# Convolution carry and state copies moved to GpSimd, block 2's outputs spread over the last block

## The chip, the cores and the metric

The kernel runs on the 8 cores of one Trainium2 chip. Each core computes one of the 8 sequences of the batch, with the same program and without exchange. The metric is the time of the slowest core in device microseconds. A core has TensorE (matrix products, results in eight banks `ps0` to `ps7`), VectorE (DVE), ScalarE (ACT), GpSimd (POOL) and SyncE (SP), each with its own queue of instructions that it does strictly in order; semaphores tie them together.

## The reference

Two layers over 2048 positions of width 1024. Layer A is a gated MLP with mixing inside chunks of 128 positions. Layer B is a causal convolution of width 4 and a gated linear recurrence, which the change touches:

```python
    xb, g = jnp.split(h @ w_in, 2, axis=-1)
    xp = jnp.pad(xb, ((0, 0), (CONV_WIDTH - 1, 0), (0, 0)))
    xc = conv_b + conv_w[CONV_WIDTH - 1] * xp[:, CONV_WIDTH - 1:CONV_WIDTH - 1 + S]
    for k in range(CONV_WIDTH - 1):
        xc = xc + conv_w[k] * xp[:, k:k + S]
    ...
    r = jax.nn.sigmoid(... xh @ gate_a_w + gate_a_b)
    i = jax.nn.sigmoid(... xh @ gate_x_w + gate_x_b)
    log_a = -RG_C * r * jax.nn.softplus(-lam)
    a = jnp.exp(log_a)
    bterm = sqrt(-expm1(2.0 * log_a)) * (i * xc)
    _, hseq = lax.associative_scan(_linear_combine, (a, bterm), axis=1)
    y = hseq * jax.nn.silu(g)
    return y @ w_out
```

Each layer adds its result to x; a normalisation by rows stands ahead of each layer and at the end.

## The kernel before

The sequence is cut into four blocks of 512 positions (`NTB`). Layer B has 12 channel tiles of 128 (`NCB`), so there are 48 tiles m, tile m of block m // 12. Time is counted in slots, 40 to a stage (`SLOTS`). Stage s works on layer A of block s: 16 slots of `V` units, 16 of `U`, `G` and gating units, 8 of outputs. Layer B of block s - 1 is mixed into the same stage. Layer B of block 3 has nothing beside it: it runs alone from slot 160 on, one tile for a slot (`ALONE` = 36, `TAIL` = 161). Every engine walks over the same slots `g` and asks tables (`X_AT`, `RI_AT`, `SCAN_AT`, `Y_AT`, `OB_AT`, ...) which steps stand in this slot. The tables and the order of the calls in each engine's loop are thus the order of work; nothing is decided at run time.

A tile of layer B goes through these steps. TensorE computes `X` into a bank (L927): `ps0` for tiles below 36, `ps0` and `ps1` in turn after. ScalarE scales it by the last convolution weight and adds the bias for all 512 columns (L1172), and in blocks 0 to 2 saves the bank's last three columns in `halo` (L1178). VectorE overwrites the first three columns with bank x weight + `hc` (L1433, the three-column instruction); `hc` holds the bias and what the last block's end adds to these columns, and is made by `carry(tb)` once for a block. Then VectorE adds the other three weights, shifted, as taps t = 2, 1, 0 (L1441). A bf16 copy (ScalarE's L1222 in blocks 0 to 2, VectorE's cast L1456 in the last) feeds the two gate products R and I (L945, L947). ScalarE makes tanh and exponential, GpSimd squares (L798), ScalarE takes roots for pairs of tiles (groups of three in the last block, L1231), VectorE forms the gated input (L1462), GpSimd multiplies it by the root (L766), VectorE scans (L1499) and copies the scan's last column into `hstate` (L1504) for the next block. `G` (L935) goes through ScalarE's tanh and VectorE's L1468, and GpSimd makes y = scan x gate (L729).

The outputs of layer B of a block are eight units of 24 matmuls (L957), each added to the residual by VectorE (L1294) when its bank is full. Block 3's own outputs come in parts: a first part of 10 matmuls for each of eight banks' worth (`P`, added at L1300), and the rest after the last tile (L969). Banks 1 to 7 (2 to 7 in the last block) are given out in the order of the units (`psum_units`), and a unit waits until the engine that reads its bank's last content is done. Layer A in a slot with `U` and `G`: ScalarE's L1142 and L1145, VectorE's L1395, L1399 and L1406, GpSimd's product (L783), which ScalarE's L1142 needs two units later. GpSimd also issues all weight loads (L693, L689), after the step that frees the buffer, and makes the powers for normalisation.

## Time and profile before

| | us |
|---|---|
| median of 3 runs (865.08 to 867.73) | 865.5 |
| the profiled execution's own time | 862.67 |
| its span on the slowest core, core 5 (the others from 851.4) | 861.1 |
| busy in the span: TensorE | 779.5 |
| VectorE | 577.4 |
| ScalarE | 479.2 |
| GpSimd | 361.0 |

The span runs from a core's first to its last instruction. The rows below are of core 5, with times from the span's start. Block 0's layer B falls in the stage from about 160 to 345 us, those of blocks 1 and 2 from 345 to 545 and from 545 to 735, the last block from 735 on. A duration in a row of several instructions is that of all of them; "[... <-X]" is how long the engine stood idle before, and what ended it.

### The profile page before, as it was taken

The numbers are of one execution on the slowest core, as the hardware profiler recorded it, in microseconds if no ns is written. First come the engines' busy times: TensorE is split into PE (matmuls) and PEld (weight loads), VectorE is DVE, ScalarE is ACT, GpSimd is POOL, SyncE is SP. The second block draws the span as 40 slices with busy tenths as digits, with TensorE's granted clock in tenths as the row PEclk, the third lists the DMA queues.
The fourth block names the chain that finished last, engine by engine and source line by source line (L and its number), as shares of the span: only waits on it lengthen the run. The fifth ranks groups of instructions, "written<-read, shape, count | busy, mean of one in ns | idle before, by whom it ended". The sixth has DMA issues, their size and how long they took to land.

```text
span 861.1 us, 14918 instructions; the slowest of 8 cores (851.4 to 861.1 us)
## 1 busy us (share of the span) xinstructions
PE 779.5 (91%) x4708; PEld 456.3 (53%) x4708; DVE 577.4 (67%) x891; ACT 479.2 (56%) x743; POOL 361.0 (42%) x321
## 2 busy tenths in 40 slices
...
GB/s 169 187 157 154 198 154 188 168 160 122 105 141 181 108 176 173 152 144 117 131 144 219 100 148 194 142 190 110 153 106 218 122 186 43 107 1 0 1 25 172
DMA packets 100013, 117.70 MB, mean 137 GB/s; under 512 B 2400, under 2 KB 94432, under 8 KB 99936
## 3 DMA queue, kind: packets, MB, share of 16 engines
...
q1 hardware_dynamic: 21120, 37.30, 14.0%
...
## 4 chain that ended last, share of the span: by engine, by line
PE 45%; DVE 20%; DMA 11%; issue 11%; ACT 8%; POOL 3%; DVEq 1%; ACTq 0%; SPq 0%; POOLq 0%
PE ps L910 11%; PE ps L957 7%; PE ps L877 7%; PE ps L888 6%; PE ps L927 5%; PE ps L935 4%; DVE THI L1499 4%; DVE XC L1441 4%; DMA x<-xa 4%; DMA vw<-a_pk 3%; DMA stg<-a_pk 3%; DVE GU L1399 3%; PE ps L862 2%; DVE TH L1395 2%; DMA xa<-x 2%
## 5 line engine op out<-in xcount | busy, mean ns | idle before, releaser
L888 PE MATMUL ps<-hTA,stg 128*128 128x512 bf16 x1024 | 234.5, 383 | 9.7 <-DVE TH L1395 7.2
L888 PEld LDWEIGHTS ps<-hTA,stg 128*128 128x128 bf16 x1024 | 99.1, 99 | 127.1 <-issue 17.5
L783 POOL TENSOR_TENSOR vn<-TH,GU 128x512 bf16<-128x512 f32 x64 | 86.1, 1346 | 130.3 <-DVE TH L1406 130.3
L1441 DVE SCALAR_TENSOR_TENSOR XC<-ps,par_sb,XC 128x511 f32<-128x511 f32 x144 | 107.8, 749 | 15.5 <-DVE XC L1433 0.5
L910 PE MATMUL ps<-stg,vn 128*128 128x256 bf16 x1024 | 115.6, 272 | 2.1 <-POOL vn L783 2.1
L910 PEld LDWEIGHTS ps<-stg,vn 128*128 128x128 bf16 x1024 | 99.8, 98 | 16.1 <-issue 2.5
L927 PE MATMUL ps<-hTB,winB 128*128 128x512 bf16 x384 | 90.7, 379 | 7.9 <-DVE XC L1441 6.0
L935 PE MATMUL ps<-hTB,winB 128*128 128x512 bf16 x384 | 90.7, 388 | 2.0 <-DVE TG L1468 1.7
L693 POOL DMA_DIRECT2D stg<-a_pk x56 | 52.1, 933 | 75.9 <-PE ps L877 37.4
L798 POOL TENSOR_TENSOR AQ<-AT 128x512 f32<-128x512 f32 x42 | 48.7, 1176 | 75.9 <-ACT AT L1109 75.9
L1362 DVE BATCH_NORM_STATS2 stats<-vn 128x6 f32<-128x512 bf16 x64 | 42.6, 687 | 49.1 <-ACT vn L1134 49.0
L1395 DVE SCALAR_TENSOR_TENSOR TH<-TH,ps 128x512 f32<-128x512 f32 x64 | 43.8, 684 | 45.7 <-ACT TH L1145 45.7
L1142 ACT ACTIVATE GU<-ps 128x512 f32<-128x512 f32 x64 | 38.1, 596 | 56.9 <-PE ps L888 32.2
L1499 DVE TENSOR_TENSOR_SCAN THI<-AT,hstate,THI 128x512 f32<-128x512 f32 x44 | 66.0, 1501 | 3.7 <-POOL THI L766 3.0
L1134 ACT ACTIVATE vn<-ps 128x512 bf16<-128x512 f32 x64 | 37.2, 593 | 54.6 <-PE ps L877 54.4
L957 PE MATMUL ps<-stg,yTB 128*128 128x256 bf16 x576 | 65.5, 273 | 0.0
L877 PE MATMUL ps<-vw,hTA 128*128 128x512 bf16 x256 | 58.9, 387 | 6.0 <-DMA vw<-a_pk 6.0
L729 POOL TENSOR_TENSOR yTB<-THI,TG 128x512 bf16<-128x512 f32 x36 | 48.7, 1365 | 33.6 <-DVE THI L1499 23.8
L935 PEld LDWEIGHTS ps<-hTB,winB 128*128 128x128 bf16 x384 | 37.8, 100 | 46.9 <-issue 6.6
L1074 ACT ACTIVATE junk<-xa 128x1024 bf16<-128x1024 f32 x28 | 29.5, 1054 | 59.1 <-DVE xa L1489 52.6
L877 PE MATMUL ps<-stg,hTA 128*128 128x512 bf16 x256 | 61.7, 394 | 0.0
L927 PEld LDWEIGHTS ps<-hTB,winB 128*128 128x128 bf16 x384 | 36.4, 98 | 47.8 <-issue 9.7
...
## 6 DMA issues: line engine op xcount, KB each, us to landing
...
```

The costliest lines, as they stand in the source:

```text
L693: e.dma_start(out=stg[n % 4][:, :].rearrange("p (r n) -> p r n", r=A_ROWS), in_=a_pk_d[p].rearrange("r p n -> p r n")).then_inc(d_stg[n % ...
L729: e.tensor_tensor(out=yB_buf(m), in0=thi_buf(m)[:, :], in1=tg_buf(m)[:, :], op=ALU.mult).then_inc(s_y, 1)
L783: e.tensor_tensor(out=vn[:, :, cc * 128:(cc + 1) * 128], in0=TH[cc % 2][:, :].rearrange("p (j t) -> p j t", j=4), in1=GU[cc % 2][:, :].rea ...
L877: ins = e.matmul(b[:, :], lhsT=hTA[:, dk, j * 128:(j + 1) * 128], rhs=wt[:, dk, :], start=(dk == 0), stop=(dk == 7))
L888: ins = e.matmul(b[:, :], lhsT=wt[:, h, dk, n0:n0 + 128], rhs=hTA[:, dk, :], start=(dk == 0), stop=(dk == 7))
L910: ins = e.matmul(b[:, j2 * 256:(j2 + 1) * 256], lhsT=vn[:, j, cc * 128:(cc + 1) * 128], rhs=wt[:, cc, :], start=(cc == 0), stop=(cc == NCA ...
L927: ins = e.matmul(x_bank(m)[:, :], lhsT=win(c, dk, 0), rhs=hTB[:, dk, :], start=(dk == 0), stop=(dk == 7))
L935: ins = e.matmul(b[:, :], lhsT=win(c, dk, 1), rhs=hTB[:, dk, :], start=(dk == 0), stop=(dk == 7))
L957: ins = e.matmul(b[:, j2 * 256:(j2 + 1) * 256], lhsT=yTB[:, c, j * 128:(j + 1) * 128], rhs=wt[:, c, :], start=(c == 0), stop=(c == NCB - 1))
L1395: e.scalar_tensor_tensor(out=TH[cc % 2][:, :], in0=TH[cc % 2][:, :], scalar=1.0, in1=bank_of[("G", u)][:, :], op0=ALU.add, op1=ALU.mult).t ...
L1441: ins = e.scalar_tensor_tensor(out=xc_buf(m)[:, sh:512], in0=x_bank(m)[:, 0:512 - sh], scalar=par[:, P_CW + t * 12 + c:P_CW + t * 12 + c + 1],
L1499: e.tensor_tensor_scan(out=thi_buf(m)[:, :], data0=at_buf(m)[:, :], data1=thi_buf(m)[:, :], initial=hstate[:, m % NCB:m % NCB + 1], op0=AL ...
```

## The change

First columns. ScalarE's result for the first three columns is now kept instead of overwritten, so the three-column instruction is gone. In block 0 nothing has to be added. In blocks 1 and 2 GpSimd adds `hc` to the three columns (`first_columns`), after the second tap and ahead of the bf16 copy, which waits for it. In the last block VectorE adds it ahead of the taps. `hc` no longer holds the bias, so `carry` has one instruction less, and neither the cleared `hc` nor the bias in it is set up at the start.

State. The copy of a scan's last column is done by GpSimd, ahead of the y product of the same tile.

Tables. `OB_LAST` deals block 2's eight output units out to slots 161 to 171 of the last block (161 to 164 before), `PART_LAST` moves the first parts, `FINAL_LAST` the squares, means and scales of block 2's final normalisation, and `B_LAST` those of the norm ahead of block 3. The numbers in `LAG` are the ones that stood in the tables before.

```diff
-XCB_AT = tile_slots(0, single=1)
-RI_AT = tile_slots(1, single=2)
+XCB_AT = tile_slots(LAG[0], single=1)
+RI_AT = tile_slots(LAG[1], single=LAG[7])
...
-OB_LAST = (1, 1, 2, 2, 3, 3, 3, 4)
+OB_LAST = (1, 2, 3, 4, 5, 7, 8, 11)
...
-PART_AT = by_slot((TAIL + (10, 11, 12, 12, 12, 13, 14, 14)[i], i) for i in range(8))
+PART_LAST = (12, 12, 13, 13, 14, 14, 14, 15)
+PART_AT = by_slot((TAIL + PART_LAST[i], i) for i in range(8))
+FINAL_LAST = ((7, 10, 10, 11), (13,), (13, 16, 17, 18))
...
@@ GpSimd, y_product
             w.wait_ge(s_h, m + 1)
+            if m < ALONE:
+                e.tensor_copy(out=hstate[:, m % NCB:m % NCB + 1],
+                              in_=thi_buf(m)[:, 511:512]).then_inc(s_hs, 1)
             w.wait_ge(s_tgb, m + 1)
@@ GpSimd
-        e.memset(hc[:, :, :], 0.0)
+        def first_columns(g):
+            for m in X_AT.get(g, ()):
+                if NCB <= m < ALONE:
+                    w.wait_ge(s_hca, m // NCB)
+                    w.wait_ge(s_cvk, 2 * m + 2)
+                    e.tensor_tensor(out=xc_buf(m)[:, 0:3], in0=xc_buf(m)[:, 0:3], in1=hc[:, m % NCB, 0:3],
+                                    op=ALU.add).then_inc(s_cvf, 1)
@@ GpSimd, loop over slots of blocks 0 to 2
                 y_products(g)
+                first_columns(g)
                 powers(g)
                 squares(g)
                 loads(g)
@@ ScalarE, bf16_copies
                 w.wait_ge(s_cv, m + 1)
+                if m >= NCB:
+                    w.wait_ge(s_cvf, m - NCB + 1)
@@ VectorE, carry
-            e.tensor_tensor(out=hc[:, :, 0:3], in0=hc[:, :, 0:3], in1=conv_b, op=ALU.add).then_inc(s_hcs, 1)
@@ VectorE, taps
-                w.wait_ge(s_hcb, 1)
-                w.wait_ge(s_hca, tb)
-                e.scalar_tensor_tensor(out=xc_buf(m)[:, 0:3], in0=x_bank(m)[:, 0:3],
-                                       scalar=par[:, P_CW + 36 + c:P_CW + 37 + c], in1=hc[:, c, 0:3],
-                                       op0=ALU.mult, op1=ALU.add).then_inc(s_cvh, 1)
+                if m >= ALONE:
+                    w.wait_ge(s_hca, tb)
+                    e.tensor_tensor(out=xc_buf(m)[:, 0:3], in0=xc_buf(m)[:, 0:3], in1=hc[:, c, 0:3],
+                                    op=ALU.add).then_inc(s_cvh, 1)
@@ VectorE, scans
-                if m < ALONE:
-                    w.wait_ge(s_h, m + 1)
-                    e.tensor_copy(out=hstate[:, m % NCB:m % NCB + 1],
-                                  in_=thi_buf(m)[:, 511:512]).then_inc(s_hs, 1)
```

TensorE at the start of the last block, before the change. L927 is X of tiles 36 to 39, L957 an output unit of block 2, L945 and L947 are gate products.

```order
L927 MATMUL ps0<-hTB_55,winB0_43 128x512 x8
L957 MATMUL ps6<-stg1_50,yTB_57 128x256 x24
L957 MATMUL ps7<-stg1_50,yTB_57 128x256 x24
L927 MATMUL ps1<-hTB_55,winB0_43 128x512 x8
L945 MATMUL ps2<-XCB0_68,waB_47 128x512
L947 MATMUL ps3<-XCB0_68,wxB_48 128x512
L957 MATMUL ps4<-stg2_51,yTB_57 128x256 x24
L957 MATMUL ps5<-stg2_51,yTB_57 128x256 x24
L957 MATMUL ps6<-stg3_52,yTB_57 128x256 x24
L927 MATMUL ps0<-hTB_55,winB0_43 128x512 x8
```

The same place in the changed kernel, where L940 is X, L970 the output unit, L958 and L960 the gate products.

```order
L940 MATMUL ps0<-hTB_55,winB0_43 128x512 x8
L970 MATMUL ps5<-stg0_49,yTB_57 128x256 x24
L940 MATMUL ps1<-hTB_55,winB0_43 128x512 x8
L958 MATMUL ps6<-XCB0_68,waB_47 128x512
L960 MATMUL ps7<-XCB0_68,wxB_48 128x512
L970 MATMUL ps2<-stg1_50,yTB_57 128x256 x24
L940 MATMUL ps0<-hTB_55,winB0_43 128x512 x8
L958 MATMUL ps3<-XCB1_69,waB_47 128x512
L960 MATMUL ps4<-XCB1_69,wxB_48 128x512
L970 MATMUL ps5<-stg1_50,yTB_57 128x256 x24
```

Between X of tile 36 and X of tile 38 five units stood; two are left, and the others follow behind later tiles.

TensorE behind the gates of the last tile (the first two rows), before the change. L969 with x10 is a first part of block 3, L935 is G of tiles 45 to 47.

```order
L945 MATMUL ps6<-XCB2_1_122,waB_47 128x512
L947 MATMUL ps7<-XCB2_1_122,wxB_48 128x512
L935 MATMUL ps2<-hTB_55,winB3_46 128x512 x8
L969 MATMUL ps3<-stg1_50,vn_56 128x256 x10
L935 MATMUL ps4<-hTB_55,winB3_46 128x512 x8
L969 MATMUL ps5<-stg2_51,vn_56 128x256 x10
L969 MATMUL ps6<-stg3_52,vn_56 128x256 x10
L935 MATMUL ps7<-hTB_55,winB3_46 128x512 x8
```

The same place in the changed kernel (L982 the first part, L948 G).

```order
L958 MATMUL ps3<-XCB2_1_122,waB_47 128x512
L960 MATMUL ps4<-XCB2_1_122,wxB_48 128x512
L948 MATMUL ps5<-hTB_55,winB3_46 128x512 x8
L982 MATMUL ps6<-stg2_51,vn_56 128x256 x10
L982 MATMUL ps7<-stg3_52,vn_56 128x256 x10
L948 MATMUL ps2<-hTB_55,winB3_46 128x512 x8
L982 MATMUL ps3<-stg0_49,vn_56 128x256 x10
L982 MATMUL ps4<-stg1_50,vn_56 128x256 x10
L982 MATMUL ps5<-stg2_51,vn_56 128x256 x10
L948 MATMUL ps6<-hTB_55,winB3_46 128x512 x8
L982 MATMUL ps7<-stg3_52,vn_56 128x256 x10
```

Six first parts stand behind the last gates instead of three, and G of tile 45 uses another bank (`ps5`) than G of tile 44 had.

GpSimd in block 1's stage at the start of the `U`, `G` units, before the change. L783 is the product of layer A, L729 y of layer B, L798 squares, L766 the product with the root.

```order
L729 TENSOR_TENSOR yTB_57<-THI2_78,TG0_80 128x512
L729 TENSOR_TENSOR yTB_57<-THI3_79,TG1_81 128x512
L715 TENSOR_TENSOR rstd_86<-ms_85,neg_half_87 128x4
L783 TENSOR_TENSOR vn_56<-TH0_64,GU0_62 128x4x128
L693 DMA stg2_51<-a_pk 128x8x512
L783 TENSOR_TENSOR vn_56<-TH1_65,GU1_63 128x4x128
L783 TENSOR_TENSOR vn_56<-TH0_64,GU0_62 128x4x128
L798 TENSOR_TENSOR AQ0_74<-AT0_70 128x512
```

The same place in the changed kernel. L723 is the state copy, L734 y, L810 the addition to the first columns, L787 the product of layer A.

```order
L723 COPY hstate_101<-THI2_78 128x1
L734 TENSOR_TENSOR yTB_57<-THI2_78,TG0_80 128x512
L723 COPY hstate_101<-THI3_79 128x1
L734 TENSOR_TENSOR yTB_57<-THI3_79,TG1_81 128x512
L810 TENSOR_TENSOR XC1_67<-XC1_67,hc_99 128x3
L717 TENSOR_TENSOR rstd_86<-ms_85,neg_half_87 128x4
L787 TENSOR_TENSOR vn_56<-TH0_64,GU0_62 128x4x128
L695 DMA stg2_51<-a_pk 128x8x512
L787 TENSOR_TENSOR vn_56<-TH1_65,GU1_63 128x4x128
L810 TENSOR_TENSOR XC0_66<-XC0_66,hc_99 128x3
L787 TENSOR_TENSOR vn_56<-TH0_64,GU0_62 128x4x128
L802 TENSOR_TENSOR AQ0_74<-AT0_70 128x512
```

Two state copies and, on either side of the power, two additions have come in; the product of layer A and the load stand behind the first of them.

## Rows read from the trace of the kernel before

**Rows 1.** The page: busy time of each engine, and the chain that ended last.

```profile
PE 779.5 (91%) x4708; PEld 456.3 (53%) x4708; DVE 577.4 (67%) x891; ACT 479.2 (56%) x743; POOL 361.0 (42%) x321
...
PE 45%; DVE 20%; DMA 11%; issue 11%; ACT 8%; POOL 3%; DVEq 1%; ACTq 0%; SPq 0%; POOLq 0%
```

**Rows 2.** Busy time by stretch: us, then PE, PEld, DVE, ACT, POOL, clock, DMA.

```profile
735.00:768.00 33.00, 31.16 (x247) 24.06 (x245) 19.65 (x38) 11.53 (x16) 3.33 (x3) 1.00 0.38 55
768.00:824.00 56.00, 42.45 (x206) 20.15 (x204) 49.17 (x75) 47.86 (x71) 31.57 (x26) 0.96 0.00 1
```

**Rows 3.** Who TensorE waited for, 160 to 345 us: total, times, longest.

```profile
PE ps L945 <- ACT XCB L1222: 4.6, 3, 2.6
PE ps L888 <- DVE TH L1395: 2.8, 2, 1.6
...
PE ps L927 <- DVE XC L1441: 2.3, 3, 1.2
```

**Rows 4.** The same view from 345 to 735 us.

```profile
PE ps L888 <- DVE TH L1395: 4.4, 2, 2.8
PE ps L927 <- DVE XC L1441: 3.8, 4, 1.5
PE ps L945 <- ACT XCB L1222: 1.5, 2, 1.2
```

**Rows 5.** VectorE in order of time, last block: start, duration [idle <-releaser].

```profile
746.56 0.22 DVE L1433 SCALAR_TENSOR_TENSOR XC<-ps,par_sb,hc 128x3 f32<-128x3 f32 x1 [2.17 <-ACT XC L1172]
...
753.44 0.22 DVE L1433 SCALAR_TENSOR_TENSOR XC<-ps,par_sb,hc 128x3 f32<-128x3 f32 x1 [2.02 <-ACT XC L1172]
...
760.75 0.69 DVE L1294 TENSOR_TENSOR rt<-rt,ps 128x512 f32<-128x512 f32 x1 [1.93 <-PE ps L957]
763.41 0.22 DVE L1433 SCALAR_TENSOR_TENSOR XC<-ps,par_sb,hc 128x3 f32<-128x3 f32 x1 [1.97 <-ACT XC L1172]
...
774.41 0.22 DVE L1433 SCALAR_TENSOR_TENSOR XC<-ps,par_sb,hc 128x3 f32<-128x3 f32 x1 [1.77 <-ACT XC L1172]
...
786.68 0.22 DVE L1433 SCALAR_TENSOR_TENSOR XC<-ps,par_sb,hc 128x3 f32<-128x3 f32 x1
...
792.43 0.22 DVE L1433 SCALAR_TENSOR_TENSOR XC<-ps,par_sb,hc 128x3 f32<-128x3 f32 x1
...
820.23 0.43 DVE L1456 CAST XCB<-XC 128x512 bf16<-128x512 f32 x1 [0.24 <-DVE XC L1441]
```

**Rows 6.** VectorE's groups by shape: busy, mean ns | idle before.

```profile
L1499 DVE TENSOR_TENSOR_SCAN THI<-AT,hstate,THI 128x512 f32<-128x512 f32 x44 | 66.0, 1501 | 3.7 <-POOL THI L766 3.0 <-DVE hstate L1504 0.4
...
L1441 DVE SCALAR_TENSOR_TENSOR XC<-ps,par_sb,XC 128x511 f32<-128x511 f32 x48 | 36.0, 750 | 5.5 <-DVE XC L1433 0.5
...
L1433 DVE SCALAR_TENSOR_TENSOR XC<-ps,par_sb,hc 128x3 f32<-128x3 f32 x48 | 10.4, 216 | 24.9 <-ACT halo L1178 16.5 <-ACT XC L1172 8.1
...
L1504 DVE COPY hstate<-THI 128x1 f32<-128x1 f32 x36 | 5.5, 154 | 3.7
```

**Rows 7.** VectorE in order of time, block 0: start, duration.

```profile
235.41 1.28 DVE L1499 TENSOR_TENSOR_SCAN THI<-AT,hstate,THI 128x512 f32<-128x512 f32 x1
...
236.89 1.28 DVE L1499 TENSOR_TENSOR_SCAN THI<-AT,hstate,THI 128x512 f32<-128x512 f32 x1
```

**Rows 8.** GpSimd's groups by shape.

```profile
L709 POOL TENSOR_TENSOR rstd<-ms,neg_half 128x1 f32<-128x1 f32 x4 | 2.2, 551 | 4.3 <-DVE ms L1266 4.3
...
L756 POOL MEMSET hstate<- 128x12 f32 x1 | 0.1, 103 | 0.0
```

**Rows 9.** TensorE in order of time, last block.

```profile
743.50 1.89 PE L927 MATMUL ps<-hTB,winB 128*128 128x512 bf16 x8 [1.83 <-DVE hTB L1281]
...
752.62 8.02 PE L957 MATMUL ps<-stg,yTB 128*128 128x256 bf16 x72
...
823.17 3.32 PE L935 MATMUL ps<-hTB,winB 128*128 128x512 bf16 x8 [1.67 <-DVE TG L1468]
```

**Rows 10.** VectorE at the end.

```profile
845.86 4.86 DVE L1294 TENSOR_TENSOR xa<-xa,ps 128x512 f32<-128x512 f32 x8
```

40 lines of the change are left out of this document (19 added, 21 removed).

## The prediction

> **What bounds the kernel now.** I read the page first: over the whole span TensorE is busy for 91% and the chain that ended last is led by it, but VectorE holds a fifth of that chain [rows 1]. An average over stages says little, so the second view is the busy time by stretch [rows 2]. Between 735 and 768 us TensorE is busy for 31.2 of 33.0 us and VectorE for only 19.7. Between 768 and 824 it is the other way round: VectorE 49.2 of 56.0, TensorE 42.5. So the last block, which runs alone, first waits for TensorE and then for VectorE. The third view is who TensorE waited for. In blocks 0 to 2 (160 to 735 us) it waits for VectorE, or for ScalarE's copy behind VectorE's taps, 4.6 + 2.8 + 2.3 = 9.7 us in the stage of block 0 [rows 3] and 4.4 + 3.8 + 1.5 = 9.7 us in the stages of blocks 1 and 2 [rows 4]. Everything else there is TensorE's own work, which the change leaves as it is. The last view is VectorE's row of work in the last block [rows 5], read tile by tile.
>
> **Part 1: the three-column instruction and the state copy leave VectorE (blocks 0 to 2).** The three-column instruction lasts 0.22 us and the tap behind it starts 0.33 us after it began; 36 of the 48 go [rows 5, 6]. The 36 state copies last 0.15 us each [rows 6]; with one between them two scans start 1.48 us apart though a scan lasts 1.28 [rows 7], and consecutive VectorE work overlaps by about 0.1, so a copy costs about 0.29. VectorE loses 36 x 0.33 + 36 x 0.29 = 22 us of work, but only what stands ahead of a TensorE wait counts. A wait for the gate product (L888 for TH) has one tile's taps and a pair of scans ahead of it: 0.33 + 2 x 0.29 = 0.9. A wait for taps or for the bf16 copy has 0.33. Block 0: 2 x 0.9 + 6 x 0.33 = 3.8 us [rows 3]. Blocks 1 and 2: 2 x 0.9 + 6 x 0.33 = 3.8 us [rows 4]. Less than the waits in each case, so none of it is capped.
>
> **Part 2: what GpSimd gets.** It gets 36 copies of one column, each ahead of a y product, and in blocks 1 and 2 24 additions of three columns. No row shows either. The nearest are a memset of 12 columns, 0.10 us, and a power of one column, 0.55 [rows 8]. I take 0.2 for each, near the memset, as neither computes anything costly; the ends are 0.1 and 0.55. Sixty of them are 12 us (6 to 33) on an engine with idle time. The length matters less than the wait: an addition waits for the second tap of its own tile, and behind it on GpSimd stand squares, the y of layer A's unit and a load of weights. VectorE does the second tap two taps (2 x 0.75 [rows 6]) after it did the unit that GpSimd would otherwise go on with. For squares in slot 17 this moves ScalarE's roots by some tenths, and y of A is held by up to 1.7 us, but ScalarE uses it two units later, and TensorE's two units of the next slot fill that time. It also delays ScalarE's bf16 copy only if GpSimd ends later than the third tap, 0.75 us after the second; at 0.2 us it doesn't. So I charge 1 us of the 3.8 in blocks 1 and 2 (ends: 0, and all 3.8 and more, below). The weights behind an addition are issued at most about 1 us later and TensorE waited for no weights in these stages. Bodies together: 3.8 + 2.8 = 6.6 at best; a wait removed by 0.33 can come back as the next engine's, so I take 4.5 (ends 0 and 7.6).
>
> On GpSimd beside VectorE the rows show 44 scans at a mean of 1.50 us [rows 6] though one undisturbed lasts 1.28 [rows 7]. The Trainium skill (SBUF — State Buffer, "Who interferes with whom") says that the two share a port pair, held for a whole instruction, which a VectorE instruction with two inputs in SBUF needs too. A scan and the copy that reads its output a moment later are such a pair, and this speaks against the change: rival B takes its result.
>
> **Part 3: start of the carried part.** The bias addition goes from each of three carries, and VectorE no longer waits for a cleared hc at the very start. The first is one short instruction, at most the 0.33 us of its neighbour [rows 5], and inside the walk below; the second is hidden, as VectorE is busy for 67% [rows 1] and has block 0's projection of layer A ahead in which only its statistics are due. Gain 0, at most 0.3 each.
>
> **Part 4: block 2's outputs dealt out.** Before, all eight output units (24 matmuls, 8.02 / 3 = 2.67 us each, [rows 9]) stood within tiles 36 to 39. VectorE's idle rows there are 2.02, 1.93, 1.97 and, at tile 40, 1.77 behind three roots and a table load on ScalarE: 7.7 us [rows 5]. Later, a tile costs VectorE 5.75 us (786.68 to 792.43) and it never waits for X; TensorE has room for a unit there. Now one unit each stands ahead of X of tiles 36 to 40, 42, 43 and 46. I walk the last block with these durations. X, started at 743.50, has its columns at VectorE at 746.56, 3.06 us later [rows 5, 9]; of it 1.75 is TensorE's (16/72 of 8.02, since its 8 matmuls have twice the columns). VectorE needs 3.4 from the three columns to the end of the cast: 0.33, three taps of 0.8 with their gaps, 0.24 of waiting and 0.43. A scan is 1.2, a residual 0.6 (0.69 in its row, overlapping by 0.1), and gated input and gated G share the rest of the 5.75: 0.58 each.
> X of tile 36 had waited 1.83 us for VectorE's hTB [rows 9], and one unit (2.67) and one residual (0.6) leave the way ahead of it; the transposes are then held by ScalarE's scaled rows instead. I take 1.5 us earlier (ends 0 and 2.4): tile 36 at VectorE at 745.0 (was 746.56). The steps go like this: tile 37's cast ends at 752.5, its gated input and a residual would free VectorE at 753.7, but TensorE has X of tile 38 done at 753.35 behind the unit, and its columns are at VectorE 1.1 us later, at 754.4. In order, from tile 37: 749.1 (was 753.44), 754.4 (was 763.41), 759.2, 765.7, 771.5, 777.9, 784.2, 790.0 (tile 44), 795.8, 802.2, 808.0 (tile 47). Tile 47's cast starts at 811.0, where it was 820.23: 9.2 us. VectorE's remaining gaps in the walk are 2.4 us, 1.3 of them at tile 40 behind the roots. But the same durations give 12 x 3.4 + 8 x 0.6 + 7 x 1.2 + 18 x 0.58 + 7.7 = 72.1 us for the 74.1 that the trace needed from 746.56 to the end of the cast; the missing 2.0 are lengthened scans and casts, of which I keep 1.5. That leaves 7.7. Units ahead of X in the full phase: beside X, G and the two gate matmuls TensorE has 5.75 - 1.75 - 1.75 - 0.44 = 1.8 us free in a tile, the unit needs 2.67, and the residual gives VectorE 0.6 more to do, so X is late by 0.3 at most, and less where it was waiting in its bank before. Hidden.
>
> **Part 5: the end.** First parts of block 3 (10 matmuls, 10/72 of 8.02 = 1.1 us each): six instead of three now stand behind the last gates, 3.3 us more for TensorE. In return G of tile 45 goes to another bank and doesn't wait 1.67 us for VectorE, and doesn't run at half speed behind that wait (3.32 instead of 1.78) [rows 9]: 3.2 back, so TensorE ends as long after the last cast as before. VectorE's eight residuals started at 845.86 [rows 10], behind three final scales and not when TensorE had its first bank ready; now the power that fed them is off GpSimd's way and scans 44 to 47 come some 2 us sooner, so residuals start with TensorE's first finished bank. Gain 1.8 (ends: -2, if a bank isn't free, and 2.5). The new order of the norm squares moves only the first two row tiles, whose transposes wait for layer A's outputs on TensorE anyway: 0.
>
> **Sum.** Last block 7.7 + 1.8 = 9.5; blocks 0 to 2, 4.5; 14.0 in all. Span 861.1, execution 862.67, so 848.7 for the profiled execution. The median of the runs, 865.5, lies 2.8 above it: 851.5.
>
> **The rivals.**
> B, GpSimd gives nothing away: the copies and additions are held up beside VectorE, a copy that waits for half a scan costs a pair of tiles as much as it saved, and the loop VectorE, GpSimd, ScalarE is as long as before. For it: the 1.50 against 1.28, and the loop is closed by GpSimd's squares. Against: most of GpSimd's new work has room around it, and 0.2 us is short. The last block's 9.5 alone: 856.
> C, the waits go wholly: the shorter loop leaves TensorE as the only bound in blocks 0 to 2, 7.6, and the last block yields the walk's 9.2 + 1.8: 18.6, 847. For it: TensorE is at 91% and each wait is short.
> D, the units ahead of X are not hidden: each of the seven costs VectorE 1 us, the last block yields 2.5 and the rest 4.5: 858.5. For it: TensorE's slack in a tile is only 1.8. Against it: the early ones fill time in which VectorE was idle anyway.
> E, slower: GpSimd's additions hold layer A's y. Fourteen of the 24 stand in slots with a unit of A; if each costs the two taps it waits for, 1.5 us, that is 21 us, less 9.5 and 3.8: +7.7, 873. It turns the sign from 0.95 us each on. Against it: ScalarE needs that y only two units later.
> F: the parts cancel within 0.3%, 865.
>
> **How the numbers follow.** Forecast 0.54 (848 to 855), B 0.20, C 0.10, D 0.09, E 0.04, F 0.03. 0.3% (2.6 us) is what a measurement can tell from no change. Faster: 0.93; same 0.03; slower 0.04. The range goes from between C and the forecast to past D: 845.5 to 860.
>
> **What would show it.** Right: VectorE's idle before the three columns of tiles 37 to 39 under 1 us each; tile 47's cast some 66 to 68 us behind tile 36's three columns (it was 73.7); no wait of TensorE for TG ahead of G of tile 45; residuals starting within 0.5 us of TensorE's first finished bank; TensorE's waits for VectorE and for the bf16 copy between 160 and 735 us down from 19.4 to about 15. Wrong: GpSimd's additions well over 0.5 us, or ScalarE's waits for GpSimd's y risen by several us in blocks 1 and 2; VectorE idle ahead of taps in tiles 40 to 46.

## The result, and the profile after

The changed kernel is slower. Its median is 874.1 us (873.5 to 877.8, four runs) beside 865.5 us for the kernel before on the same chip; the ratio of the means is 1.0101, 95% interval 1.0061 to 1.0141. A fourth execution of the kernel before took 970.2 us, in a slower state that comes and goes whatever the kernel, and no ratio below has such executions in it. I had forecast 851.5 us and given "slower" a chance of 0.04. The profiled execution took 874.28 us, its span 872.7 us on core 1.

The page of the changed kernel, the lines that answer to [rows 1] and [rows 6]: busy time of each engine, the chain that ended last, then groups (busy, mean ns | idle before, by releaser).

```profile
PE 787.5 (90%) x4708; PEld 459.6 (53%) x4708; DVE 575.4 (66%) x815; ACT 479.0 (55%) x743; POOL 373.2 (43%) x380
...
PE 54%; DVE 18%; issue 10%; DMA 8%; ACT 6%; POOL 2%; DVEq 1%; ACTq 0%; POOLq 0%; SPq 0%
...
L1408 DVE SCALAR_TENSOR_TENSOR GU<-GU,TH 128x512 f32<-128x512 f32 x64 | 58.0, 907 | 11.9 <-DVE TH L1404 11.5
...
L1507 DVE TENSOR_TENSOR_SCAN THI<-AT,hstate,THI 128x512 f32<-128x512 f32 x44 | 60.8, 1414 | 1.0 <-POOL THI L770 0.9
```

The group that answers to L1408 in the kernel before:

```profile
L1399 DVE SCALAR_TENSOR_TENSOR GU<-GU,TH 128x512 f32<-128x512 f32 x64 | 52.3, 818 | 11.1 <-DVE TH L1395 10.8 <-ACT GU L1142 0.3
```

VectorE does 76 instructions less and TensorE the same 4708, yet TensorE is busy 8 us longer. The page alone does not tell where. I cut both spans at the same work: each stage's first transposes of `xa` (of `xs` for the last block) on TensorE.

| TensorE reaches | before | after | stage that ends there, before to after |
|---|---|---|---|
| layer B of block 0 | 161.83 | 163.44 | |
| of block 1 | 347.30 | 345.68 | 185.5 to 182.2 |
| of block 2 | 548.76 | 556.70 | 201.5 to 211.0 |
| of block 3 | 732.77 | 750.56 | 184.0 to 193.9 |
| the end | 861.1 | 872.7 | 128.3 to 122.1 |

Block 0's stage and the last block became shorter by 3.2 and 6.2 us. The stages of blocks 1 and 2, the only ones with GpSimd's additions, became longer by 9.6 and 9.9. The two spans are of different cores (5 and 1), but all eight agree: as means over the cores, block 0's stage went from 184.8 to 181.1 us, the stages of blocks 1 and 2 together from 382.4 to 401.9, and the last block from 128.5 to 122.1. Busy time by stretch over these two stages, of the kernel before:

```profile
347.30:732.77 385.47, 371.72 (x2272) 219.09 (x2273) 280.14 (x417) 233.73 (x367) 175.12 (x149) 0.99 0.84 145
```

and of the changed kernel:

```profile
345.68:750.56 404.88, 377.52 (x2272) 220.14 (x2273) 281.08 (x367) 233.69 (x367) 185.57 (x197) 0.97 0.78 138
```

The same 2272 matmuls; TensorE idle 13.8 us before and 27.4 us after (stretch less busy), and 5.8 us longer busy, with the mean granted clock at 0.97 instead of 0.99. So 19.4 us = 13.6 us of waits + 5.8 us of slower matmuls around them. The other thing to see: VectorE has 50 instructions less but 0.9 us more of busy time.

Waits in the changed kernel, 345 to 740 us: of TensorE (beside [rows 4]), of ScalarE for GpSimd, and GpSimd's own (total, times, longest).

```profile
PE ps L901 <- DVE TH L1404: 8.5, 7, 3.0
PE ps L923 <- POOL vn L787: 5.0, 2, 3.8
PE ps L948 <- DVE TH L1415: 4.9, 2, 2.8
PE ps L958 <- ACT XCB L1237: 4.7, 6, 1.8
...
PE ps L940 <- DVE XC L1449: 3.1, 5, 1.1
...
ACT L1246 <- POOL AQ L802: 15.7, 8, 5.6
ACT GU L1155 <- POOL vn L787: 14.4, 8, 3.3
...
POOL XC L810 <- DVE XC L1449: 96.1, 23, 10.2
```

ScalarE's waits for squares (L802, read by the roots at L1246; L798 and L1231 before) and for layer A's product, in the kernel before:

```profile
ACT GU L1142 <- POOL vn L783: 8.9, 5, 3.0
...
ACT L1231 <- POOL AQ L798: 0.6, 1, 0.6
```

GpSimd stands 96.1 us in front of its additions (L810). One such place, GpSimd in order of time (start, duration, [idle <-releaser]):

```profile
701.19 0.19 POOL L810 TENSOR_TENSOR XC<-XC,hc 128x3 f32<-128x3 f32 x1 [6.57 <-DVE XC L1449]
701.69 0.94 POOL L695 DMA_DIRECT2D stg<-a_pk  x1 [0.30 <-issue]
702.65 1.27 POOL L787 TENSOR_TENSOR vn<-TH,GU 128x512 bf16<-128x512 f32 x1
703.87 0.18 POOL L723 COPY hstate<-THI 128x1 f32<-128x1 f32 x1
704.00 1.26 POOL L734 TENSOR_TENSOR yTB<-THI,TG 128x512 bf16<-128x512 f32 x1
705.22 0.17 POOL L723 COPY hstate<-THI 128x1 f32<-128x1 f32 x1
705.35 1.25 POOL L734 TENSOR_TENSOR yTB<-THI,TG 128x512 bf16<-128x512 f32 x1
```

and VectorE beside it:

```profile
697.98 0.69 DVE L1408 SCALAR_TENSOR_TENSOR GU<-GU,TH 128x512 f32<-128x512 f32 x1 [0.53 <-DVE TH L1404]
698.79 0.75 DVE L1415 SCALAR_TENSOR_TENSOR TH<-ps,par_sb,biasT 128x512 f32<-128x512 f32 x1
699.45 2.44 DVE L1449 SCALAR_TENSOR_TENSOR XC<-ps,par_sb,XC 128x511 f32<-128x511 f32 x3
701.82 0.68 DVE L1404 SCALAR_TENSOR_TENSOR TH<-TH,ps 128x512 f32<-128x512 f32 x1
702.67 4.49 DVE L1408 SCALAR_TENSOR_TENSOR GU<-GU,TH 128x512 f32<-128x512 f32 x1 [0.18 <-DVE TH L1404]
707.27 0.75 DVE L1415 SCALAR_TENSOR_TENSOR TH<-ps,par_sb,biasT 128x512 f32<-128x512 f32 x1
```

Layer A's unit is ready for GpSimd at 699.5 (L1415). The addition keeps GpSimd until the second tap is done, then comes the issue of a weight load that stands behind it (0.30 + 0.94 us), and the product (L787) starts at 702.65: 3.1 us late, not the 1.7 of two taps. It starts 0.02 us ahead of VectorE's L1408, and four more GpSimd instructions follow without a gap, the last until 706.60. VectorE's instruction, 0.69 us for the unit before (at 697.98), ends at 707.16, after all five: 4.49 us. The next two units of layer A are late by the difference. The stage of block 1 has one such place too, at 497.00 us with 4.61, and each of the eight cores has these two and no other L1408 over 2 us there. At the same place before, GpSimd, whose load issue stood in idle time behind the product of the unit before:

```profile
684.57 0.94 POOL L693 DMA_DIRECT2D stg<-a_pk  x1
690.47 1.26 POOL L783 TENSOR_TENSOR vn<-TH,GU 128x512 bf16<-128x512 f32 x1 [4.96 <-DVE TH L1406]
```

and VectorE:

```profile
689.50 0.75 DVE L1406 SCALAR_TENSOR_TENSOR TH<-ps,par_sb,biasT 128x512 f32<-128x512 f32 x1
...
693.71 1.03 DVE L1399 SCALAR_TENSOR_TENSOR GU<-GU,TH 128x512 f32<-128x512 f32 x1 [0.18 <-DVE TH L1395]
694.85 0.75 DVE L1406 SCALAR_TENSOR_TENSOR TH<-ps,par_sb,biasT 128x512 f32<-128x512 f32 x1
```

From one unit's last step to the next 5.35 us before (689.50 to 694.85) and 8.48 after (698.79 to 707.27). A little later TensorE pays:

```profile
708.17 1.89 PE L948 MATMUL ps<-hTB,winB 128*128 128x512 bf16 x8 [2.08 <-DVE TH L1415]
709.89 1.80 PE L923 MATMUL ps<-stg,vn 128*128 128x256 bf16 x15
715.46 3.79 PE L923 MATMUL ps<-stg,vn 128*128 128x256 bf16 x17 [3.76 <-POOL vn L787]
```

The 17 matmuls behind the wait of 3.76 us take 3.79 us, against 1.80 for 15: the granted clock was 0.50 from 715.46 to 719.20, TensorE's lower level (1.2 GHz), behind that wait, and 1.00 from 709 to 711.

### The profile page after: what moved, and what is told of

Read it like the earlier page. It is cut to its first block, busy times and chain, and to the rows that moved or that the text cites. A ratio compares the mean times of both kernels' runs of the same rounds, so it can differ in the third digit from the quotient of the medians.

```text
span 872.7 us, 14874 instructions; the slowest of 8 cores (862.4 to 872.7 us)
## 1 busy us (share of the span) xinstructions
PE 787.5 (90%) x4708; PEld 459.6 (53%) x4708; DVE 575.4 (66%) x815; ACT 479.0 (55%) x743; POOL 373.2 (43%) x380
## 4 chain that ended last, share of the span: by engine, by line
PE 54%; DVE 18%; issue 10%; DMA 8%; ACT 6%; POOL 2%; DVEq 1%; ACTq 0%; POOLq 0%; SPq 0%
PE ps L923 13%; PE ps L901 10%; PE ps L890 8%; PE ps L970 6%; PE ps L948 5%; DVE XC L1449 5%; PE ps L940 5%; DMA x<-xa 3%; DVE GU L1408 3%; PE ps L875 3%; DMA stg<-a_pk 3%; PE ps L982 2%; DVE TH L1404 2%; DVE THI L1507 2%; DMA vw<-a_pk 2%
## 5 line engine op out<-in xcount | busy, mean ns | idle before, releaser
L787 POOL TENSOR_TENSOR vn<-TH,GU 128x512 bf16<-128x512 f32 x64 | 86.1, 1346 | 104.1 <-DVE TH L1415 103.7
L923 PE MATMUL ps<-stg,vn 128*128 128x256 bf16 x1024 | 118.6, 277 | 7.0 <-POOL vn L787 7.0
L940 PE MATMUL ps<-hTB,winB 128*128 128x512 bf16 x384 | 91.7, 382 | 5.3 <-DVE XC L1449 3.9
L948 PE MATMUL ps<-hTB,winB 128*128 128x512 bf16 x384 | 91.3, 388 | 4.9 <-DVE TH L1415 4.9
L1404 DVE SCALAR_TENSOR_TENSOR TH<-TH,ps 128x512 f32<-128x512 f32 x64 | 43.4, 679 | 49.3 <-ACT TH L1158 49.3
L1155 ACT ACTIVATE GU<-ps 128x512 f32<-128x512 f32 x64 | 38.3, 598 | 62.3 <-PE ps L901 33.7
L802 POOL TENSOR_TENSOR AQ<-AT 128x512 f32<-128x512 f32 x42 | 49.2, 1189 | 47.1 <-ACT AT L1122 47.1
L970 PE MATMUL ps<-stg,yTB 128*128 128x256 bf16 x576 | 66.1, 273 | 0.0
L1408 DVE SCALAR_TENSOR_TENSOR GU<-GU,TH 128x512 f32<-128x512 f32 x64 | 58.0, 907 | 11.9 <-DVE TH L1404 11.5
L948 PEld LDWEIGHTS ps<-hTB,winB 128*128 128x128 bf16 x384 | 37.8, 100 | 50.5 <-issue 10.1
L970 PEld LDWEIGHTS ps<-stg,yTB 128*128 128x128 bf16 x576 | 56.4, 98 | 10.6
L1507 DVE TENSOR_TENSOR_SCAN THI<-AT,hstate,THI 128x512 f32<-128x512 f32 x44 | 60.8, 1414 | 1.0 <-POOL THI L770 0.9
L940 PEld LDWEIGHTS ps<-hTB,winB 128*128 128x128 bf16 x384 | 36.6, 98 | 45.7 <-issue 8.4
## 6 DMA issues: line engine op xcount, KB each, us to landing
stg<-b_out POOLq DMA_DIRECT2D x12, 768.0 KB, 11.2
```

Of the source, the lines that this page charges most:

```text
L787: e.tensor_tensor(out=vn[:, :, cc * 128:(cc + 1) * 128], in0=TH[cc % 2][:, :].rearrange("p (j t) -> p j t", j=4), in1=GU[cc % 2][:, :].rea ...
L923: ins = e.matmul(b[:, j2 * 256:(j2 + 1) * 256], lhsT=vn[:, j, cc * 128:(cc + 1) * 128], rhs=wt[:, cc, :], start=(cc == 0), stop=(cc == NCA ...
L940: ins = e.matmul(x_bank(m)[:, :], lhsT=win(c, dk, 0), rhs=hTB[:, dk, :], start=(dk == 0), stop=(dk == 7))
L948: ins = e.matmul(b[:, :], lhsT=win(c, dk, 1), rhs=hTB[:, dk, :], start=(dk == 0), stop=(dk == 7))
L970: ins = e.matmul(b[:, j2 * 256:(j2 + 1) * 256], lhsT=yTB[:, c, j * 128:(j + 1) * 128], rhs=wt[:, c, :], start=(c == 0), stop=(c == NCB - 1))
L1404: e.scalar_tensor_tensor(out=TH[cc % 2][:, :], in0=TH[cc % 2][:, :], scalar=1.0, in1=bank_of[("G", u)][:, :], op0=ALU.add, op1=ALU.mult).t ...
```

## The experiments

Three theories, with the letters that the expectations use. **Hold** (H): GpSimd's queue is in order, so the wait for the second tap delays layer A's product, the squares and the loads. **Work** (P): GpSimd's copies and additions get in each other's and VectorE's way, wherever they wait. **Tables** (T): the new order in the last block costs. A fourth, C in the expectations: ScalarE's bf16 copy now waits for GpSimd. Every ratio below is against the kernel before on the same chip, in brackets its 95% interval. "Stages 1+2" is TensorE's time over the stages of blocks 1 and 2, cut as above: 385.5 us before, 404.9 in the changed kernel. It is of the slowest core; the cores of one execution lie up to 8 us apart in it, so means over all eight are given where a difference is small. The diffs show the lines that matter; "..." marks what is left out.

### Additions on VectorE, ahead of the taps (fc_dve)

```diff
@@ GpSimd, loop over slots
-                first_columns(g)
@@ ScalarE, bf16_copies
-                if m >= NCB:
-                    w.wait_ge(s_cvf, m - NCB + 1)
...
@@ VectorE, taps
-                if m >= ALONE:
+                if m >= NCB:
...
```

What is left out makes VectorE's `carry` and its taps wait for VectorE's own additions.

> The changed kernel, but the additions to the first columns of blocks 1 and 2 are made by VectorE ahead of its taps, as in the last block, and GpSimd no longer waits for a second tap. The state copies stay on GpSimd. Theory H (GpSimd's queue is held by the wait for the second tap, and layer A's products, the squares and the loads behind it come late): the 9.6 and 9.9 us that the stages of blocks 1 and 2 gained go, the last block and block 0 stay as they are, so 874 - 19.5 = 854.5, at most 1 to 3 more because VectorE has 24 short instructions again: 852 to 858, ratio to the kernel before 0.985 to 0.991. Theory P (GpSimd's copies and additions stand in each other's and VectorE's way at the shared port): the 36 copies are still there, only 24 of 60 go, so at most some 8 us come back: 864 to 870. Theory T (the loss is made by the order of the tables, which differs only in the last block): unchanged, 872 to 876.

Measured: 0.9845 (0.9805 to 0.9885), median 849.1 us; stages 1+2 380.6 us. Hold's number, a little better. It leaves no work out and beats both kernels.

### State copies back on VectorE (cp_dve)

```diff
@@ GpSimd, y_product
-            if m < ALONE:
-                e.tensor_copy(out=hstate[:, m % NCB:m % NCB + 1],
-                              in_=thi_buf(m)[:, 511:512]).then_inc(s_hs, 1)
@@ VectorE, scans
+                if m < ALONE:
+                    w.wait_ge(s_h, m + 1)
+                    e.tensor_copy(out=hstate[:, m % NCB:m % NCB + 1],
+                                  in_=thi_buf(m)[:, 511:512]).then_inc(s_hs, 1)
```

> The changed kernel, but the 36 state copies are back on VectorE behind its scans; GpSimd's 24 additions with their wait for the second tap stay. Theory H: the loss stays, and VectorE gets 0.29 us per copy back, of which 2 to 4 us stand ahead of a wait of TensorE: 874 to 878, ratio 1.010 to 1.016. Theory P: the copies are most of the new work on GpSimd (36 x 0.38 us in the trace, 0.17 undisturbed), and without them most of the loss goes: 858 to 864. The stages of blocks 1 and 2 last 211 and 194 us in the changed kernel; by H they stay within 2 us of that, by P they fall to about 204 and 186.

Measured: 1.0187 (1.0135 to 1.0238), stages 1+2 404.0 us. The copies on GpSimd are not the loss, and moving them to GpSimd looks like a gain. "Work" had at most 864 us, 1.002, and misses by 1.7%; "Hold" had up to 1.016, which lies within the interval.

### The same addition one slot later on GpSimd (defer)

```diff
-            for m in X_AT.get(g, ()):
+            for m in X_AT.get(g - 1, ()):
```

> The changed kernel, but GpSimd adds to the first columns one slot later in its own order, behind the y products of the next slot; the wait, the work and the engine are the same. By then the second tap is done. Theory H: the hold goes from GpSimd, 874 - 19.5 = 854.5, plus what ScalarE's bf16 copy loses by waiting for a later GpSimd step, which no row prices (0 to 8 us): 852 to 863. Theory P: the work beside VectorE is the same, so 870 to 876. If the bf16 copy's wait rather than the hold is what costs (theory C), this kernel is slower than the changed one: above 878.

Measured: 0.9869 (0.9833 to 0.9906), stages 1+2 384.4 us. Same engine, same work, same wait; only the place in the queue differs. The later place is not wholly free: over the eight cores stages 1+2 are 382.6 us, and 378.9 in fc_dve, with TensorE's wait for the bf16 copy (345 to 740 us) at 5.1 beside 2.1.

### The new tables alone (tables)

The code of before with the four changed tables.

> The kernel before with the changed tables alone (block 2's outputs, first parts, final squares and scales, norm ahead of block 3); no instruction changes its engine. Theories H and P agree: blocks 0 to 2 as before, and the last block shorter by the 6 us that the comparison of the two traces shows there: 859 to 861, ratio 0.992 to 0.995. Theory T: slower than before, 872 or more. If the 6 us need the state copies and the power off VectorE's and GpSimd's way as well, it is 861 to 865. My forecast had 9.5 us for the last block, 856.

Measured: 0.9895 (0.9860 to 0.9931), median 853.3 us; the last block 120.4 us, stages 1+2 384.4. "Tables" falls. The ratio is 9.1 us of 865.5, the last block alone 7.9; I had expected 0.992 to 0.995.

### The wait without the work, the work without the wait (wait_only, op_only)

```diff
@@ wait_only
                     w.wait_ge(s_cvk, 2 * m + 2)
-                    e.tensor_tensor(out=xc_buf(m)[:, 0:3], in0=xc_buf(m)[:, 0:3], in1=hc[:, m % NCB, 0:3],
-                                    op=ALU.add).then_inc(s_cvf, 1)
...
@@ op_only
-                    w.wait_ge(s_hca, m // NCB)
-                    w.wait_ge(s_cvk, 2 * m + 2)
-                    e.tensor_tensor(out=xc_buf(m)[:, 0:3], in0=xc_buf(m)[:, 0:3], in1=hc[:, m % NCB, 0:3],
-                                    op=ALU.add).then_inc(s_cvf, 1)
+                    w.wait_ge(s_cvf, m - NCB + 1)
+                    e.tensor_tensor(out=scr[:, 0:3], in0=scr[:, 0:3], in1=scr[:, 4:7],
+                                    op=ALU.add).then_inc(s_cvf, 1)
...
```

In op_only the new wait is for GpSimd's own addition before. In both, ScalarE's bf16 copy and VectorE's `carry` don't wait for GpSimd either, and both leave out the carried part of the first three columns in blocks 1 and 2.

> The changed kernel without the additions of blocks 1 and 2: GpSimd waits at the same place for the second tap, but does no instruction, and ScalarE's bf16 copy does not wait for GpSimd. The carried part of the first three columns is left out in blocks 1 and 2. Theory H (the wait alone holds what stands behind it): as slow as the changed kernel, 868 to 875 beside a kernel before of 865.5, ratio 1.003 to 1.012. Theory C (the loss is in ScalarE's copy that waits for GpSimd): 850 to 856, ratio 0.982 to 0.989. Theory P (work at the shared port): the 24 additions are gone, the copies stay, 866 to 871 if it has its share.

> The changed kernel with the work but not the wait: GpSimd does 24 additions of three columns at the same places on columns of its own that nobody else touches; the carried part of the first three columns is left out in blocks 1 and 2. Theory H: the loss goes wholly, as in the kernel with the additions on VectorE or a slot later: ratio to the kernel before 0.983 to 0.989, 851 to 856 at a kernel before of 865.5. Theory P: the additions cost the same as in the changed kernel, ratio 1.005 to 1.012.

Measured: wait_only 1.0090 (1.0074 to 1.0106), stages 1+2 403.3 us; op_only 0.9843 (0.9822 to 0.9864), 376.8 us. The wait without an instruction behind it brings the whole loss, within the intervals; with 24 additions on GpSimd and no wait the kernel is as fast as fc_dve, which has none there. ScalarE's copy didn't wait for GpSimd in wait_only, so that wait (C) isn't the cause either.

### Where the addition stands in GpSimd's slot (pos_last, pos_mid, sq_first, ld_first)

GpSimd's order in a slot is: root product, layer A's product, y of layer B, addition, powers, squares, weight loads. The one line moves, as here in sq_first; pos_mid and defer also take the tiles of the slot before.

```diff
-                first_columns(g)
                 powers(g)
                 squares(g)
+                first_columns(g)
                 loads(g)
```

> The changed kernel with GpSimd's additions moved behind the powers, the squares and the weight loads of their slot, and still ahead of the next slot's root product, y of layer A and y of layer B. The held squares and loads are freed, the held layer A product is not. If the loss is made by y of layer A (my rival E: 14 slots with a unit at up to 1.5 us): it stays, ratio 1.007 to 1.012. If it is made by the squares and with them ScalarE's roots, or by late weight loads: it goes, ratio 0.985 to 0.990. Half of each: about 0.998. I lean to the first, since the two longest waits of TensorE for GpSimd are for vn: 0.6 to 0.3 to 0.1.

> The changed kernel with GpSimd's additions one slot later, behind the root product of the next slot and ahead of its y of layer A and y of layer B. Against the kernel with the additions behind these products, which had a ratio of 0.987: if y of layer A is what suffers, this one is slow by what is left of the hold; the second tap of the slot before is mostly done by then, so 0.988 to 0.995. If the root product at the next slot's start (and with it VectorE's scans) is the victim of the late position, this one is at 0.985 to 0.989 while the one behind the loads is at 1.005 or more.

> The changed kernel with GpSimd's additions behind the powers and squares of their slot, and still ahead of its weight loads. Ratios so far: 1.010 in front of powers, squares and loads, 0.994 behind all three. If the squares (and the roots that ScalarE makes of them) are the victim: 0.992 to 0.997. If the loads are: 1.006 to 1.012, since they are still held.

> The mirror: powers, weight loads, additions, squares. The squares stay behind the wait for the second tap, the loads do not. If the squares are the victim: 1.005 to 1.012, or above if a load's own wait holds them longer. If the loads are: 0.992 to 0.997. ScalarE's waits for the squares ahead of its roots (15.7 us in 8 in the changed kernel, none with the additions behind the loads) should be there again.

| place of the addition | ratio | stages 1+2, us | mean of the eight cores |
|---|---|---|---|
| ahead of powers, squares, loads (the changed kernel) | 1.0101 (1.0061 to 1.0141) | 404.9 | 401.9 |
| behind powers and squares (sq_first) | 1.0053 (1.0033 to 1.0073) | 398.1 | 396.4 |
| behind powers and loads (ld_first) | 1.0016 (0.9996 to 1.0035) | 392.9 | 392.5 |
| behind all three (pos_last) | 0.9938 (0.9914 to 0.9961) | 389.4 | 386.4 |
| and behind the next root product (pos_mid) | 0.9949 (0.9923 to 0.9974) | 391.6 | 387.7 |
| and behind the next product of A and y of B (defer) | 0.9869 (0.9833 to 0.9906) | 384.4 | 382.6 |

My expectations were either-or, and no single step was the victim: freeing squares gives a part, freeing loads gives a larger one, freeing layer A's product and the y of layer B, which defer moves together, nearly all the rest, freeing the root product nothing. The row at 701.69 above shows how a load can count. While GpSimd idled for VectorE, an issue of a load was free; behind the wait it lies between the second tap and layer A's product. ScalarE's wait for squares, 345 to 740 us, in ld_first:

```profile
ACT L1246 <- POOL AQ L802: 24.3, 10, 5.3
```

and in pos_last:

```profile
ACT L1246 <- POOL AQ L802: 5.3, 4, 1.9
```

The squares' lateness alone is thus no measure of the time: 24.3 us of it in the faster of the two middle kernels, and 11.2 in the slower (sq_first). The 5.3 of pos_last are what the expectation of ld_first calls none.

L1408 bears on how the loss divides. The two of over 2 us are still there in sq_first (3.97 and 4.50); ld_first has one of 2.2 us in these stages, and pos_last none (its group below, 0.80 us at the mean where the kernel before has 0.82). Yet pos_last's stages 1+2 are 8.8 us longer than fc_dve's (389.4 and 380.6), 7.5 as means over the cores. So about a third of the loss stands without any lengthened L1408; the rest goes when squares and loads are ahead of the wait, and L1408's length with it.

```profile
L1408 DVE SCALAR_TENSOR_TENSOR GU<-GU,TH 128x512 f32<-128x512 f32 x64 | 51.3, 801 | 11.8 <-DVE TH L1404 11.5 <-ACT GU L1155 0.3
```

### Which of the 24 holds cost (late_u, late_rest)

```diff
@@ late_u (late_rest has "not" ahead of 15)
+            late = lambda q: 15 < q % SLOTS <= 32
-            for m in X_AT.get(g, ()):
+            for m in ([] if late(g) else X_AT.get(g, [])) + (X_AT.get(g - 1, []) if late(g - 1) else []):
```

> The changed kernel with only those of GpSimd's additions one slot later that stand in slots 16 to 32 of a stage, where layer A has its U and G units (14 of the 24 in slots that GpSimd gives a layer A product). All 24 one slot later gave 0.987, none later 1.010. If the holds cost by layer A's y alone, as my rival E had it, nearly all comes back: 0.986 to 0.990. If they cost evenly by count: 0.996 to 0.998. Since squares and loads behind the additions had a part each, the holds in the V slots should cost too: I expect 0.992 to 0.998.

> The mirror: only the additions outside slots 16 to 32 one slot later (the V units and the outputs), those beside U and G at their place with the hold. By rival E the loss stays: 1.006 to 1.011. If evenly by count: about 1.000. If the V slots' holds of squares and weight loads are the larger part: 0.990 to 0.997. I expect 0.998 to 1.006, the mirror of the other kernel within what their intervals leave.

Measured: late_u 0.9892 (0.9861 to 0.9924), late_rest 1.0113 (1.0093 to 1.0134). Clearer than I expected: the holds beside layer A's `U` and `G` units carry the whole loss, those in other slots nothing measurable: 382.5 us for stages 1+2 as a mean over the cores in late_u, 382.6 in defer. TensorE's waits of late_rest, 345 to 740 us:

```profile
PE ps L902 <- DVE TH L1405: 8.5, 7, 3.0
PE ps L924 <- POOL vn L787: 5.1, 2, 3.8
PE ps L949 <- DVE TH L1416: 4.9, 2, 2.8
```

They are those of the changed kernel within 0.1 us; in late_u these three are 3.1, none and none.

### Copies alone, and the old tables with the new code (fc_cp_dve, old_tables)

> The changed kernel with both the additions and the state copies on VectorE. It prices the move of the copies alone, against the kernel with only the additions on VectorE (0.9845). My sum had the copies' part at up to 2 x 0.58 us for each stage's two waits behind scans, some 2.3 us, 0.003 of the time: 0.986 to 0.990. The rival that a copy on GpSimd gives nothing away: 0.983 to 0.986. From the pair changed kernel and copies on VectorE (1.010 and 1.019) one would read 0.009: 0.993.

Measured: 0.9895 (0.9860 to 0.9930), against 0.9845 with the copies on GpSimd. The intervals overlap a little; the pair changed kernel and cp_dve shows the same sign with 0.009. A gain of about 0.5%, 4 us, is likely; block 0's stage, with the copies on VectorE, lasts 182.4 to 184.4 us on the eight cores, and 178.2 to 181.3 in fc_dve. VectorE's scans in the page of cp_dve:

```profile
L1504 DVE TENSOR_TENSOR_SCAN THI<-AT,hstate,THI 128x512 f32<-128x512 f32 x44 | 66.3, 1508 | 1.6 <-POOL THI L767 0.8
```

Their mean is 1.51 us with the copies on VectorE and 1.41 with them on GpSimd (group L1507 above): 44 x 0.09 = 4 us of shorter scans that I had not counted. Why they are shorter no run shows.

> The changed code with the tables of before: block 2's outputs, the first parts, the final squares and the norm stand where they stood. If the tables' gain is the same here as alone (0.0105): ratio 1.019 to 1.022, and a last block of about 129 us where the changed kernel has 122.1. If the hold had eaten part of the last block's gain: 1.014 to 1.018.

Measured: 1.0186 (1.0147 to 1.0226), the last block 129.9 us. The tables are worth 0.0085 here and 0.0105 alone, the same within the intervals.

## Why the prediction was wrong

**Part 2 failed, and by one term: the hold, which I charged at 1 us.** The stages of blocks 1 and 2 became 19.4 us longer against before, and are 24.3 longer than fc_dve's (404.9 - 380.6), which has the gains without the hold. By the ratios 1.0101 - 0.9845 = 0.0256, 22 us. I had the geometry right: which wait, which two taps, what is queued behind. Three steps in pricing it were wrong.

- "Held by up to 1.7 us, but ScalarE uses it two units later." Layer A has two buffers of `TH` and `GU`, so ScalarE's L1155 for unit n + 2 waits for the product of unit n. Its waits for it went from 8.9 to 14.4 us, so the slack of two units on which I relied was already used up in places. The trace of before shows it, and the prediction made no use of it.
- Only the taps were counted, not what comes behind them. The load issue had been done in idle time (684.57 above) and now stood, with the new addition, between tap and product, 0.19 + 0.30 + 0.94 us: 3.1 us for 1.7. pos_last, with squares and load ahead of the wait, got 16 of the 26 thousandths back by order alone. For the squares I had a delay of some tenths; ScalarE's waits for them rose from 0.6 to 15.7 us.
- Lateness made GpSimd's work come in one piece, beside VectorE's L1408 with two inputs in SBUF: 4.49 us for 0.69. The mean of L1408 went from 0.82 to 0.91 us, 64 x 0.09 = 5.7 us. The Trainium skill (SBUF — State Buffer, "Who interferes with whom") says that a VectorE instruction with two SBUF inputs contends with GpSimd's reads, that the shared port pair is an exclusive lock, and that the order of issue decides who blocks. The trace agrees that one is blocked, and shows a VectorE instruction blocked through five of GpSimd's in a row; the order it doesn't settle, as VectorE's row starts 0.02 us behind GpSimd's product here and 0.08 us ahead of it at 497.00.

**Rival E was the case, with 0.04.** It took the 14 slots beside a unit of layer A at 1.5 us each, 21 us, and 873 us in all; measured were 874.1, and late_u and late_rest show that just those slots count. What I held against it was the point about two units above. The question to ask was what ScalarE's existing waits for this product become when it is 2 to 3 us later. The equal size is in part luck, as the 14 holds were not of one size: a hold costs more than two taps where it bites and nothing where GpSimd had slack.

**The rest of part 2.** An addition lasts 0.19 us, a state copy 0.38 at the mean (0.17 alone); I took 0.2 for each. op_only shows that the additions' work costs nothing measurable. Rival B, that GpSimd gives nothing away, most likely falls: without the hold (fc_dve), the code change is worth 0.9845 against 0.9895 for the tables alone, 4.3 us, where I had 4.5 with the hold's 1 us in it. The intervals overlap, but the four runs of fc_dve (846.8 to 850.9) all lie below the four of tables (852.5 to 854.2).

**Part 1.** In block 0, where nothing is held, the stage became 3.2 us shorter, 3.7 as a mean over the cores; I had 3.8. In the twelve traces with this code for block 0 the stage lasted 179.6 to 183.1 us, in the two with the old code 185.5 and 186.9. TensorE's waits from 160 to 345 us for taps and for L1404 (L1395 before) fell from 5.1 to 2.0. Over 160 to 735 us, though, TensorE's waits for VectorE and for the bf16 copy rose to 27.8, plus 5.0 for GpSimd's product. Before they were 21.6; my 19.4 had left out 2.2 us of short ones, and I had said about 15. My own sign for "wrong", ScalarE's risen waits for layer A's product, is there as well.

**Part 3.** Nothing there shows; block 0's layer A ends 1.6 us later in the changed kernel, but the eight cores of that one execution reach this point between 159.3 and 164.7 us, so 0.3 can't be seen.

**Part 4: the mechanism was right, the size too large.** From tile 36's columns to tile 47's cast the trace has 69.1 us (763.23 to 832.30); I had 66 to 68, and it was 73.7. VectorE was idle for 0, 1.12 and 0.25 us ahead of the columns of tiles 37 to 39, just over the bound once. The missing time is in VectorE's own rows:

```profile
763.23 0.16 DVE L1442 TENSOR_TENSOR XC<-XC,hc 128x3 f32<-128x3 f32 x1 [2.46 <-ACT XC L1185]
...
787.87 2.12 DVE L1507 TENSOR_TENSOR_SCAN THI<-AT,hstate,THI 128x512 f32<-128x512 f32 x1
...
809.98 0.63 DVE L1442 TENSOR_TENSOR XC<-XC,hc 128x3 f32<-128x3 f32 x1
810.72 2.46 DVE L1449 SCALAR_TENSOR_TENSOR XC<-ps,par_sb,XC 128x511 f32<-128x511 f32 x3
...
832.30 0.43 DVE L1464 CAST XCB<-XC 128x512 bf16<-128x512 f32 x1 [0.24 <-DVE XC L1449]
```

The three-column instruction read a bank before and never took more than 0.22 us; it now reads two tiles in SBUF, and four of twelve took 0.62 to 0.64. Each of the four ended within 0.03 us of the end of the GpSimd product that it ran beside, as the one at 809.98:

```profile
809.08 1.51 POOL L734 TENSOR_TENSOR vn<-THI,far 128x512 bf16<-128x512 f32 x1 [1.68 <-DVE THI L1507]
```

The walk charged 0.33 us from this instruction to the first tap. It was 0.75 in these four tiles, 0.62 in tile 36 and 0.27 in the other seven, 1.6 us more in all. One scan of 2.12 us, 2.04 to the next start where the walk had 1.2, is 0.8 more. That is 2.4 of the 3.1 us by which my walk's 66.0 fell short. The trace of tables, which keeps the old three-column instruction, bears it out: its twelve last 0.22 us at most, four of them wholly beside a GpSimd product too, and from the first of them to tile 47's cast it needs 67.8 us.

```profile
743.93 0.22 DVE L1435 SCALAR_TENSOR_TENSOR XC<-ps,par_sb,hc 128x3 f32<-128x3 f32 x1 [2.17 <-ACT XC L1174]
...
811.74 0.43 DVE L1458 CAST XCB<-XC 128x512 bf16<-128x512 f32 x1 [0.24 <-DVE XC L1443]
```

Rival D, units not hidden, isn't seen: no idle ahead of the columns of tiles 41 to 47.

**Part 5 failed.** TensorE doesn't wait for `TG` ahead of G of tile 45, as I said, but the slow G moved one tile up, behind a wait for the cast:

```profile
826.81 0.51 PE L958 MATMUL ps<-XCB,waB 128*128 128x512 bf16 x1 [2.16 <-DVE XCB L1464]
...
827.55 3.27 PE L948 MATMUL ps<-hTB,winB 128*128 128x512 bf16 x8
```

The residuals still start behind three final scales:

```profile
851.59 1.28 DVE L1507 TENSOR_TENSOR_SCAN TH<-AT,hstate,TH 128x512 f32<-128x512 f32 x1 [2.05 <-POOL TH L770]
852.79 4.66 DVE L1328 SCALAR_TENSOR_TENSOR rt<-rt,rstd,nfw 128x1024 f32<-128x1024 f32 x3
857.38 4.86 DVE L1309 TENSOR_TENSOR xa<-xa,ps 128x512 f32<-128x512 f32 x8
```

From the last cast to the end it is 40.4 us, and was 40.9: 0.5 instead of 1.8. I moved the scans nearer and left out what held the last one, a wait of 2.29 us for GpSimd's product with the root (at 840.08 below, before the change), of which 2.05 stayed.

```profile
840.08 1.28 DVE L1499 TENSOR_TENSOR_SCAN TH<-AT,hstate,TH 128x512 f32<-128x512 f32 x1 [2.29 <-POOL TH L766]
```

So the last block gave 6.2 us in this pair of traces instead of 9.5: 1.1 of it ahead of tile 36's columns (my walk had 1.5), 4.6 in the walk, 0.5 behind it. The trace of tables gives 7.9, as its walk is 1.3 us shorter, and its ratio 9.1; these two don't agree to the us. In the fourteen traces with the new tables the last block lasts 120.4 to 123.8 us, in the two with the old ones 128.3 and 129.9, so 6 to 8 us is what the traces bear out.

Left open: why some slots with a unit absorb a hold and others not, since the kernels change all of a kind at once; and, beyond the third of the loss that pos_last shows without a lengthened L1408, how the rest divides between L1408, the late loads and the late squares, since no run takes one of them alone.
